# First four blocks of the output weights: high parts made on GpSimd behind the last projection instead of on ScalarE

## The chip, the cores and the metric

The kernel runs on one core of a Trainium2 chip. Its time is the device time of one execution in microseconds (us). Before the change it is 2118.35 us, the median of 3 runs (2117.65 to 2119.77).

## What is computed

One inference step of one encoder layer, for 1024 new frames of a prompt and 32 of a running stream (1056 rows together), width 1024, all in float32:

```
x = x + 0.5 * SwiGLU_1(rms(x))
h = rms(x);  proj = h @ w_in            # 256 conv + 8 heads x 64 forgetting attention + 4 heads x 64 memory attention
y_mem = softmax(rms(q) @ mk.T * 0.125) @ mv     # 256 memory tokens; mk, mv from rms(mem) @ w_mem_kv, or a cache
x = x + concat(y_conv, y_fox, y_mem) @ w_out
x = x + 0.5 * SwiGLU_2(rms(x));  x = rms_final(x)
```

The change touches only how `w_out` (1024 x 1024) is prepared, and it sits beside the computation of the last two heads of `y_mem`.

## The kernel before

**Products in three passes.** TensorE multiplies in a format (fp32r) with fewer mantissa bits than float32. To keep float32 accuracy every operand is split into a high part, which is a copy rounded to that format, and a low part, which is the difference between the original and the high part. A product is then high*high + high*low + low*high, the three matmuls of `split3` (L271, L272, L273). So each weight block of 128 x 1024 costs one copy (high part) and one subtraction (low part) before TensorE may use it.

**Stages.** FFN 1, norm, gated convolution (2 units), four pairs of heads of the forgetting attention ("fox"), two pairs of heads of the memory attention ("mem"), output product, FFN 2, final norm. Each engine has its own instruction queue, written out in program order; nothing is reordered at run time, and engines wait for each other by semaphores that count upwards.

**One pair of heads (`attend`).** TensorE computes the projections (for a memory pair five: three chunks of the queries, keys, values; the values are last; each adds one to the semaphore `A["proj"]`). ScalarE squares them, VectorE and ScalarE form the reciprocal root of the mean square of each head (`rstd` on VectorE, L1460 to L1464, with Newton steps), and VectorE scales (L1918). The normed queries and keys are then split: ScalarE makes high parts (L1304, L1296), VectorE the low parts of the queries (`q_lo`, L1941), a second, shifted copy of the keys' high parts (`k_parts`, a cast, L1928) and the keys' low parts (L1933). TensorE then makes rough scores (L2329), VectorE takes their row maxima (`smax`, L1957). With the maxima TensorE makes the exact scores (`keyed`, L2375 and L2376), ScalarE the exponentials (`exps`, L1344), TensorE weighs the values with them (`weigh`, L2407), and ScalarE and VectorE divide by the sums and write the mixed rows (L1352, L1354, L1965 to L1972).

**Weights of a pair.** SyncE loads three raw blocks into the four slots of `w_raw` once the previous pair's low parts are made. GpSimd (`split_in`, L914 and L897) makes both parts of them for the next pair: a copy, then the subtraction, three times. It starts this when the pair's last projection is done and when `A["kdve"]` says that VectorE is through with `k_parts` of that pair.

**Output weights.** After the last pair's weights are split, SyncE loads the first four blocks of `w_out` into `w_raw` (L791). They wait there for the high and low tiles `w_hi`, `w_lo`, which the last projection still reads. ScalarE copies the high parts, `w_out_hi(b)` at L1260, one behind each of the first four exponentials of the last pair; GpSimd makes the low parts at L956 as they come. For blocks 4 to 7, whose loads go into the same slots once a low part is done, ScalarE makes the high parts (L1263) after all values are weighed, together with the high parts of the mixed rows (`mix_hi`, L1272), and VectorE makes the low parts of the mixed rows (`mix_lo`, L1899). The output product (`out_product`) goes over blocks 0 to 3 first, then 4 to 6, then 7.

Of the kernel before, what the change touches and what calls it, by code (L numbers as in the profile page):

```python
# [16 lines left out]
F32 = mybir.dt.float32  # L17
F32R = mybir.dt.float32r
BF16 = mybir.dt.bfloat16
ACT = mybir.ActivationFunctionType  # L20
# [11 lines left out]
def hybrid_step(nc, i, o):  # L32
# [12 lines left out]
    KT = D // P  # L45
# [18 lines left out]
    with ctx:  # L64
        def sb(name, shape, dt=F32, scope=ctx):
            return scope.enter_context(nc.sbuf_tensor(name, shape, dt))

        def sem(name):
            return ctx.enter_context(nc.semaphore(name))
# [7 lines left out]
        raw = sb("w_raw", [P, 4, KT * P])  # L77
# [7 lines left out]
        whi = sb("w_hi", [P, 4, KT * P], F32R)  # L85
        wlo = sb("w_lo", [P, 4, KT * P], F32R)
# [119 lines left out]
        woh = sb("w_out_hi", [P, 4, D], F32R, es)  # L206
        wol = sb("w_out_lo", [P, 4, D], F32R, es)
# [22 lines left out]
        def semaphores(tag, names):  # L230

            return {n: sem(f"{tag}_{n}") for n in names.split()}
# [11 lines left out]
        A = semaphores("att", "ck_loaded cv_loaded minusF_loaded proj squares sums rough nrm vcopied cturned past khi kdve "  # L244
                       "qhi qlo tturned tcopied scores smax mturned mcopied keyed expd pv rough_sum mixed stored")
        s_init = sem("attention_constants")
        MIX = semaphores("mix", "stored loaded0 loaded1 loaded2 hi lo")
        OUT = semaphores("w_out", "loaded0 loaded1 loaded2 loaded3 hi lo done resid")
        s_xkeep, s_xback = sem("x_kept"), sem("x_back")
        mp = semaphores("memprep", "loaded scaled act dve turned hi lo")  # L250
        fin = semaphores("final", "turned dve act gain stored_a stored_b stored_c")
# [4 lines left out]
        NG = len(ATTEND)  # L256
# [4 lines left out]
        w_in, w_out = i["w_in"][0], i["w_out"][0]  # L261
# [25 lines left out]
        def span(kind, n):  # L287

            what, _, c = PROJ[kind][n]
            return (0, NMEM) if kind == "mem" and what != "q" else CHUNKS[c]  # L290
# [90 lines left out]
        NPROJ = {k: len(PROJ[k]) for k in PROJ}  # L381
# [4 lines left out]
        NB = {k: len(BLOCKS[k]) for k in BLOCKS}  # L386
# [3 lines left out]
        def upto(counts, g):  # L390

            return sum(counts[k] for k, _ in ATTEND[:g])
# [157 lines left out]
        def _(sp):  # L550
# [13 lines left out]
            def load_gate(u):  # L564
                load_pair(WG[RUNS[u][0]], RUNS[u][1], 0, FFN["gate_loaded"])

            def load_up(u):
                load_pair(WU[RUNS[u][0]], RUNS[u][1], 2, FFN["up_loaded"])
# [221 lines left out]
            def load_w_out(b):  # L790
                sp.dma_start(raw[:, b % 4, :], w_out[b * P:(b + 1) * P, :]).then_inc(OUT[f"loaded{b % 4}"], 16)  # L791

# [38 lines left out]
            for b in range(4, 7):  # L831
                sp.wait_ge(OUT["lo"], b - 3)
                load_w_out(b)
            for b in range(3, 7):
                sp.wait_ge(MIX["lo"], b - 2)
                sp.dma_start(mst[:, b % 3, :], mix_rows[b]).then_inc(MIX[f"loaded{b % 3}"], 16)
            sp.wait_ge(OUT["lo"], 4)
            load_w_out(7)
            sp.wait_ge(A["pv"], upto(NB, NG))
            sp.wait_ge(A["stored"], upto(NSTORED, NG))  # L840
            sp.dma_start(xT[:, :, :], x_spill).then_inc(s_xback, 16)
            sp.wait_ge(OUT["lo"], 6)
            load_gate(NU)
            sp.wait_ge(OUT["lo"], KT)
            load_up(NU)
            sp.wait_ge(OUT["resid"], 24)
            for z in (1, 0):
# [14 lines left out]
        def _(pool):  # L862
# [42 lines left out]
            def split_in(v):  # L905

                if MIXER[v - 1][0] == "conv":
                    pool.wait_ge(CONVS["proj"], 9 * v)
                else:
                    pool.wait_ge(A["proj"], upto(NPROJ, v - ITER["conv"]))  # L910
                    pool.wait_ge(A["kdve"], 4 * upto(NKP, v - ITER["conv"]))
                pool.wait_ge(W["loaded"], 48 * v + 48)
                for b in range(3):
                    pool.tensor_copy(whi[:, w_slot(v, b), :], raw[:, b, :]).then_inc(W["hi"], 1)  # L914
                    w_lo(v, b)
# [29 lines left out]
            for v in range(ITER["conv"] + 1, len(MIXER)):  # L945
# [4 lines left out]
                        pool.tensor_tensor(meml[:, ks, :], memf[h], memh[:, ks, :].bitcast(F32), ALU.subtract)\  # L950
                            .then_inc(mp["lo"], 1)
                split_in(v)
            for b in range(KT):
                pool.wait_ge(OUT["hi"], b + 1)
                h, l = (whi, wlo) if b < 4 else (woh, wol)
                pool.tensor_tensor(l[:, b % 4, :], raw[:, b % 4, :], h[:, b % 4, :].bitcast(F32), ALU.subtract)\  # L956
                    .then_inc(OUT["lo"], 1)
            ffn(1)

# [2 lines left out]
        def _(act):  # L962
# [291 lines left out]

            def w_out_hi(b):

                act.wait_ge(OUT[f"loaded{b % 4}"], 16 * (b // 4) + 16)
                if b < 4:
                    act.wait_ge(A["proj"], upto(NPROJ, NG))
                    act.activation(whi[:, b, :], raw[:, b, :], ACT.Copy).then_inc(OUT["hi"], 1)  # L1260
                else:
                    act.wait_ge(A["pv"], upto(NB, NG))
                    act.activation(woh[:, b - 4, :], raw[:, b - 4, :], ACT.Copy).then_inc(OUT["hi"], 1)  # L1263

            def mix_hi(b):
                if b < KT - 1:
                    act.wait_ge(MIX[f"loaded{b % 3}"], 16 * (b // 3) + 16)
                    src = mst[:, b % 3, :]
                else:
                    act.wait_ge(A["mixed"], 18 * NG)  # L1270
                    src = mixf[:, :]
                act.activation(hh[:, b, :], src, ACT.Copy).then_inc(MIX["hi"], 1)  # L1272

            def attend(g):
# [32 lines left out]
                def tokens(q):  # L1307
                    what, t0, nt, b, at = TT[kind][q]
                    act.wait_ge(A["tturned"], tt0 + max(x for x, y in enumerate(TT[kind]) if y[0] == what and y[3] == b) + 1)
                    n = tile_rows(kind, t0)  # L1310
                    src = PS[0:n, 512 * b + at:512 * b + at + nt * P].rearrange("p (t n) -> p t n", t=nt)
                    if what == "k":
                        act.activation(ktok[0:n, t0:t0 + nt, :], src, ACT.Copy).then_inc(A["tcopied"], 1)
                        return
                    for j in range(PAIR):
                        mm = act.activation(VO[0:n, t0:t0 + nt, j, half_rows(j)], src[:, :, half_rows(j)], ACT.Copy)
                    mm.then_inc(A["tcopied"], 1)
# [15 lines left out]
                def exps(n):  # L1333
                    j, kc, kr, vo, q0, w = BLOCKS[kind][n][0:6]
                    act.wait_ge(A["keyed"], b0 + n + 1)
                    if b0 + n >= 4:
                        act.wait_ge(A["pv"], b0 + n - 3)
                    dst = PRT[0:kr, (b0 + n) % 4, 0:w]
                    src = bank(SBANK[n % 3], w, kr)
                    if kind == "fox":  # L1340
                        act.activation(dst, src, ACT.Exp, bias=Ftok[0:kr, vo, it * PAIR + j:it * PAIR + j + 1])\
                            .then_inc(A["expd"], 1)
                    else:
                        act.activation(dst, src, ACT.Exp).then_inc(A["expd"], 1)  # L1344

                def sum_rough(x):
                    n, j, b, w, s = PARTS[kind][x]
                    r = half_rows(1 - j)
                    act.wait_ge(A["pv"], b0 + n + 1)
                    act.wait_ge(A["mixed"], 18 * g + 3 * x)  # L1350
                    at = 2 * (6 * g + x)
                    act.activation(lr[r, 0:w], bank(b, w)[r], ACT.Ln).then_inc(A["rough_sum"], 1)  # L1352
                    act.wait_ge(A["rough_sum"], at + 1)
                    act.activation(lr[r, 0:w], lr[r, 0:w], ACT.Exp, scale=-1.0).then_inc(A["rough_sum"], 1)  # L1354

                def v_copy(n):
                    s, w = span(kind, n)
                    act.wait_ge(A["proj"], proj0 + n + 1)
                    act.activation(vT[:, s:s + w], bank(PBANK[kind][n], w), ACT.Copy).then_inc(A["vcopied"], 1)
# [45 lines left out]
                last = g == NG - 1  # L1405
                done = 0
                for n in range(NB[kind]):
                    exps(n)
                    if kind == "fox" and n == max(V_BEHIND):
                        v_copy(8)  # L1410
                    if kind == "fox" and n == V_TURNED:
                        tokens(5)
                        tokens(6)
                    if done < 6 and n >= PARTS[kind][done][0] + 3:
                        sum_rough(done)
                        done += 1
                    for h in range(2):
                        if n == TURN2[kind][h]:
                            maxima(3 + h)
                    if last and n < 4:  # L1420
                        w_out_hi(n)
                    if last and 5 <= n < 9:
                        mix_hi(n - 5)
                for x in range(done, 6):
# [1123 lines left out]
```

## Time and profile before

| | |
|---|---|
| median of 3 runs | 2118.35 us (2117.65 to 2119.77) |
| profiled execution, time | 2121.49 us |
| profiled execution, span from first to last instruction | 2119.7 us |
| mean granted TensorE clock | 0.985 of 2.4 GHz |
| TensorE busy | 2045.4 us, 96% of the span |
| VectorE busy | 1307.6 us, 62% |
| ScalarE busy | 999.2 us, 47% |
| GpSimd busy | 437.3 us, 21% |

A timeline row gives the start of an instruction in us from the span's start, its duration in us, the engine, the line of the kernel, the operation, output and inputs with their shapes, how many such instructions are merged into the row ("x2"), and in brackets how long the engine was idle before it and what it then waited for. PE is TensorE, DVE VectorE, ACT ScalarE, POOL GpSimd, SPq the queue of SyncE. An instruction that waits for a semaphore has not started; one that has started but can't proceed for another reason shows a longer duration. The tensor `banks` is PSUM; all other tiles named here are in SBUF. Ends of matmuls are modelled.

### The profile page before, as it was taken

How to read it: one execution, taken by the hardware profiler on the slowest of the kernel's cores; microseconds unless marked ns; L12 is line 12 of the kernel's file. 1: busy time of each engine (PE TensorE's matmuls, PEld its weight loads, DVE VectorE, ACT ScalarE, POOL GpSimd, SP SyncE). 2: the span in 40 equal slices, each digit the busy share in tenths (PEclk: the TensorE clock that was granted, in tenths of full speed). 3: DMA queues.
4: the chain of work that ended last, by engine and by line, in shares of the span. 5: the costliest groups of instructions: out<-in, count | busy, mean ns of one | idle time of the engine just before them, and what ended most of it. 6: DMA issues, size and time to landing. Idle time of an engine off the chain costs nothing. (4 is left out here: it accounts for less than half of the span.)

```text
span 2119.7 us, 35783 instructions
## 1 busy us (share of the span) xinstructions
PE 2045.4 (96%) x14090; PEld 1945.3 (92%) x14090; DVE 1307.6 (62%) x2099; ACT 999.2 (47%) x1698; POOL 437.3 (21%) x213
## 2 busy tenths in 40 slices
PE   5999999999999999999999889989999999999998
PEld 5999999999999999786876668989999999999997
DVE  7999557983425754654645555499975589723323
ACT  6556344554434431565455553165553456533323
POOL 0000000005666642101011212000000000166662
PEclk8999999999999999999999989999999999999999
DMA  6544324545755436321120135054542355475742
GB/s 226 136 144 131 91 72 144 166 136 188 241 195 176 140 120 44 99 65 46 51 76 24 51 114 176 1 162 142 147 114 71 91 168 160 133 271 174 241 140 112
DMA packets 296917, 274.52 MB, mean 130 GB/s; under 512 B 29928, under 2 KB 238952, under 8 KB 296496
## 3 DMA queue, kind: packets, MB, share of 16 engines
q1 hardware_dynamic: 296752, 272.25, 43.1%
q8 instruction: 113, 1.85, 0.4%
q14 instruction: 52, 0.43, 0.1%
HBM read 222.41 MB, written 49.80 MB: 128 GB/s over the span
## 5 line engine op out<-in xcount | busy, mean ns | idle before, releaser
L271 PE MATMUL banks<-hforms_hi,w_hi 128*128 128x264 f32 x2112 | 601.5, 285 | 15.9 <-DVE hforms_lo L1664 12.7
L272 PE MATMUL banks<-hforms_lo,w_hi 128*128 128x264 f32 x2112 | 601.8, 285 | 0.0
L273 PE MATMUL banks<-hforms_hi,w_lo 128*128 128x264 f32 x2112 | 600.6, 284 | 0.0
L889 POOL TENSOR_TENSOR w_lo<-w_raw,w_hi 128x1024 fp32r<-128x1024 f32 x132 | 322.0, 2443 | 1207.2 <-ACT w_hi L1093 1207.2
L271 PEld LDWEIGHTS banks<-hforms_hi,w_hi 128*128 128x128 f32 x2112 | 398.3, 189 | 18.9 <-issue 14.4
L273 PEld LDWEIGHTS banks<-hforms_hi,w_lo 128*128 128x128 f32 x2112 | 397.7, 188 | 0.0
L272 PEld LDWEIGHTS banks<-hforms_lo,w_hi 128*128 128x128 f32 x2112 | 397.3, 188 | 0.1
L271 PE MATMUL banks<-acts_a,w_hi 128*128 128x352 f32 x960 | 309.9, 323 | 0.0
L273 PE MATMUL banks<-acts_a,w_lo 128*128 128x352 f32 x960 | 309.2, 322 | 0.0
L272 PE MATMUL banks<-acts_a,w_hi 128*128 128x352 f32 x960 | 309.0, 322 | 0.0
L1093 ACT ACTIVATE w_hi<-w_raw 128x1024 fp32r<-128x1024 f32 x132 | 139.5, 1058 | 283.1 <-PE banks L273 260.8
L271 PE MATMUL banks<-h_hi,w_hi 128*128 128x352 f32 x576 | 198.8, 345 | 5.1 <-DVE vT L1891 3.0
L273 PE MATMUL banks<-h_hi,w_lo 128*128 128x352 f32 x576 | 186.4, 324 | 0.0
L272 PE MATMUL banks<-h_lo,w_hi 128*128 128x352 f32 x576 | 186.2, 323 | 0.0
L271 PEld LDWEIGHTS banks<-acts_a,w_hi 128*128 128x128 f32 x960 | 180.3, 188 | 0.2
L272 PEld LDWEIGHTS banks<-acts_a,w_hi 128*128 128x128 f32 x960 | 180.3, 188 | 0.2
L273 PEld LDWEIGHTS banks<-acts_a,w_lo 128*128 128x128 f32 x960 | 180.2, 188 | 0.0
L1027 ACT ACTIVATE w_hi<-w_raw 128x512 fp32r<-128x512 f32 x228 | 142.7, 626 | 56.4 <-PE banks L273 54.8
L1027 ACT ACTIVATE w_hi<-w_sums 128x1024 fp32r<-128x1024 f32 x112 | 118.7, 1059 | 85.1 <-PE banks L273 77.8
L1558 DVE TENSOR_TENSOR w_lo<-w_raw,w_hi 128x512 fp32r<-128x512 f32 x228 | 156.1, 685 | 0.2
L1692 DVE TENSOR_TENSOR acts_a<-acts_f,acts_a 128x704 fp32r<-128x704 f32 x60 | 107.1, 1796 | 59.6 <-ACT acts_a L1081 59.6
L1567 DVE TENSOR_TENSOR w_lo<-w_sums,w_hi 128x1024 fp32r<-128x1024 f32 x112 | 136.5, 1219 | 0.3
(266 smaller groups left out, 3582.0 us busy)
## 6 DMA issues: line engine op xcount, KB each, us to landing
w_raw<-in_w_ffn_down SPq DMA_DIRECT2D x132, 512.0 KB, 3.8
w_raw<-in_w_ffn_gate SPq DMA_DIRECT2D x76, 512.0 KB, 5.3
w_raw<-in_w_ffn_up SPq DMA_DIRECT2D x76, 512.0 KB, 5.1
act_rows<-act_f SPq DMA_DIRECT2D x44, 528.0 KB, 2.9
acts_f<-act_rows SPq DMA_DIRECT2D x66, 352.0 KB, 4.1
w_raw<-in_w_in SPq DMA_DIRECT2D x20, 512.0 KB, 5.8
x_spill<-xT SPq DMA_DIRECT2D x4, 2112.0 KB, 8.5
xT<-x_spill SPq DMA_DIRECT2D x6, 1408.0 KB, 9.2
```

What stands on the lines that cost most here:

```text
L271: eng.matmul(out, w_hi, x_hi, start=first, stop=False, skip_group_check=added)
L272: eng.matmul(out, w_hi, x_lo, start=False, stop=False, skip_group_check=added)
L273: return eng.matmul(out, w_lo, x_hi, start=False, stop=last, skip_group_check=added)
L889: pool.tensor_tensor(wlo[:, wd_slot(e), :], raw[:, wd_slot(e), :], whi[:, wd_slot(e), :].bitcast(F32), ALU.subtract)\
L1027: act.activation(slots(whi, wxh, G[q], n), src, ACT.Copy).then_inc(f[f"{which}_hi"], 1)
L1093: act.activation(whi[:, wd_slot(e), :], raw[:, wd_slot(e), :], ACT.Copy).then_inc(f["wd_hi"], 1)
L1558: dve.tensor_tensor(slots(wlo, wxl, slot, 1), r[:, at:at + 1, :], slots(whi, wxh, slot, 1).bitcast(F32), ALU.subtract).then_inc(f[f"{which ...
L1567: dve.tensor_tensor(slots(wlo, wxl, slot, 2), SS[:, 2 * part:2 * part + 2, :], slots(whi, wxh, slot, 2).bitcast(F32), ALU.subtract)\
L1692: dve.tensor_tensor(acts(p)[:, 1, :, :], astg[:, m % 4, :, :], acts(p)[:, 0, :, :].bitcast(F32), ALU.subtract).then_inc(f["act_lo"], 1)
```

## The change

ScalarE no longer makes the high parts of blocks 0 to 3; the calls of `w_out_hi` between the exponentials go. GpSimd makes them: it waits until the last projection of the last pair is done (`A["proj"]`) and until a block is loaded, copies it to `w_hi` and then subtracts, block after block. It does not wait for `A["kdve"]`. A new semaphore, `hi_early`, counts these copies. Blocks 4 to 7 are made as before, with the count of `OUT["hi"]` now starting at block 4.

```diff
-            for b in range(KT):
-                pool.wait_ge(OUT["hi"], b + 1)
-                h, l = (whi, wlo) if b < 4 else (woh, wol)
-                pool.tensor_tensor(l[:, b % 4, :], raw[:, b % 4, :], h[:, b % 4, :].bitcast(F32), ALU.subtract)\
+            pool.wait_ge(A["proj"], upto(NPROJ, NG))
+            for b in range(4):
+                pool.wait_ge(OUT[f"loaded{b}"], 16)
+                pool.tensor_copy(whi[:, b, :], raw[:, b, :]).then_inc(OUT["hi_early"], 1)
+                pool.wait_ge(OUT["hi_early"], b + 1)
+                pool.tensor_tensor(wlo[:, b, :], raw[:, b, :], whi[:, b, :].bitcast(F32), ALU.subtract)\
+                    .then_inc(OUT["lo"], 1)
+            for b in range(4, KT):
+                pool.wait_ge(OUT["hi"], b - 3)
+                pool.tensor_tensor(wol[:, b % 4, :], raw[:, b % 4, :], woh[:, b % 4, :].bitcast(F32), ALU.subtract)\
                     .then_inc(OUT["lo"], 1)
...
-                act.wait_ge(OUT[f"loaded{b % 4}"], 16 * (b // 4) + 16)
-                if b < 4:
-                    act.wait_ge(A["proj"], upto(NPROJ, NG))
-                    act.activation(whi[:, b, :], raw[:, b, :], ACT.Copy).then_inc(OUT["hi"], 1)
-                else:
-                    act.wait_ge(A["pv"], upto(NB, NG))
-                    act.activation(woh[:, b - 4, :], raw[:, b - 4, :], ACT.Copy).then_inc(OUT["hi"], 1)
+                act.wait_ge(OUT[f"loaded{b % 4}"], 32)
+                act.wait_ge(A["pv"], upto(NB, NG))
+                act.activation(woh[:, b - 4, :], raw[:, b - 4, :], ACT.Copy).then_inc(OUT["hi"], 1)
...
-                    if last and n < 4:
-                        w_out_hi(n)
```

## Rows read from the trace of the kernel before

**Rows 1.** The page: busy us, share of the span and instructions of each engine.
```profile
PE 2045.4 (96%) x14090; PEld 1945.3 (92%) x14090; DVE 1307.6 (62%) x2099; ACT 999.2 (47%) x1698; POOL 437.3 (21%) x213
```

**Rows 2.** Timeline (start us, us, what [idle before]), TensorE, last two pairs.
```profile
1209.56 1.15 PE L2407 MATMUL banks<-probsT,v_and_ones 128*128 128x512 f32 x2
...
1248.04 0.28 PE L273 MATMUL banks<-memT_hi,w_lo 128*128 128x256 f32 x1
...
1262.69 1.89 PE L2407 MATMUL banks<-probsT,v_and_ones 128*128 128x512 f32 x2
...
1284.58 0.61 PE L271 MATMUL banks<-h_hi,w_hi 128*128 128x352 f32 x1
```

**Rows 3.** Timeline, VectorE, last pair, around the keys.
```profile
1248.42 0.42 DVE L1460 SCALAR_TENSOR_TENSOR head_rstd<-banks,head_r 128x256 f32<-128x256 f32 x1
1248.88 0.43 DVE L1462 SCALAR_TENSOR_TENSOR head_rstd<-head_rstd,head_r 128x256 f32<-128x256 f32 x1
1249.34 0.43 DVE L1464 SCALAR_TENSOR_TENSOR head_rstd<-head_rstd,head_r 128x256 f32<-128x256 f32 x1
1249.80 0.48 DVE L1918 SCALAR_TENSOR_TENSOR kT<-banks,head_gains,head_rstd 128x256 f32<-128x256 f32 x1
1250.32 1.07 DVE L1941 TENSOR_TENSOR q_hi_lo<-qT,q_hi_lo 64x352 fp32r<-64x352 f32 x2
1251.42 0.87 DVE L1928 CAST k_hi_twice<-kT 64x512 fp32r<-64x512 f32 x2
1252.33 1.41 DVE L1933 TENSOR_TENSOR k_lo_and_one<-kT,k_hi_twice 64x512 fp32r<-64x512 f32 x2
```

**Rows 4.** Timeline, ScalarE, fourth and fifth exponentials of both pairs.
```profile
1211.45 0.60 ACT L1344 ACTIVATE probsT<-banks 128x512 f32<-128x512 f32 x1 [1.05 <-PE banks L2376]
...
1216.61 0.60 ACT L1344 ACTIVATE probsT<-banks 128x512 f32<-128x512 f32 x1 [0.82 <-PE banks L2376]
...
1265.32 0.60 ACT L1344 ACTIVATE probsT<-banks 128x512 f32<-128x512 f32 x1 [0.41 <-PE banks L2376]
...
1269.55 1.04 ACT L1260 ACTIVATE w_hi<-w_raw 128x1024 fp32r<-128x1024 f32 x1
1270.50 0.57 ACT L1344 ACTIVATE probsT<-banks 128x512 f32<-128x512 f32 x1
```

**Rows 5.** Windows: stretch, busy us (count) by engine, PEclk, DMA share, GB/s.
```profile
1244.00:1246.00 2.00, 2.00 (x19) 2.00 (x18) 1.02 (x2) 1.94 (x6) 0.00 (x0) 1.00 0.03 12
...
1262.00:1264.00 2.00, 2.00 (x6) 1.17 (x4) 0.62 (x2) 2.00 (x5) 1.88 (x1) 0.50 0.00 0
```

**Rows 6.** Timeline, SyncE's DMA queue, the first four output-weight blocks.
```profile
1235.68 2.28 SPq L791 DMA_DIRECT2D w_raw<-in_w_out  x4
```

**Rows 7.** Timeline, GpSimd, three places.
```profile
688.88 5.69 POOL L889 TENSOR_TENSOR w_lo<-w_raw,w_hi 128x1024 fp32r<-128x1024 f32 x2
...
825.29 1.30 POOL L914 CAST w_hi<-w_raw 128x1024 fp32r<-128x1024 f32 x1
...
1200.73 1.04 POOL L914 CAST w_hi<-w_raw 128x1024 fp32r<-128x1024 f32 x1 [12.98 <-issue]
1201.85 2.36 POOL L897 TENSOR_TENSOR w_lo<-w_raw,w_hi 128x1024 fp32r<-128x1024 f32 x1
```

**Rows 8.** Timeline, VectorE, beside the first two of these.
```profile
692.24 0.51 DVE L1460 SCALAR_TENSOR_TENSOR norm_rstd<-banks,norm_r 128x352 f32<-128x352 f32 x1
692.78 2.18 DVE L1462 SCALAR_TENSOR_TENSOR norm_rstd<-norm_rstd,norm_r 128x352 f32<-128x352 f32 x1
...
822.93 4.01 DVE L1870 SCALAR_TENSOR_TENSOR qT<-conv_in,conv_weights,qT 128x320 f32<-128x320 f32 x2 [0.72 <-ACT qT L1241]
```

**Rows 9.** Durations (min/median/max ns) of line L1899 by stretch, and of L956.
```profile
L1899 DVE TENSOR_TENSOR h_lo<-mix_again,h_hi x4: 1241/1241/1260, 1275.0 to 1284.6; 128x1056 fp32r<-128x1056 f32 x4
...
L1899 DVE TENSOR_TENSOR h_lo<-mix_again,h_hi x3: 3326/3450/3467, 1291.6 to 1298.2; 128x1056 fp32r<-128x1056 f32 x3
...
L956 POOL TENSOR_TENSOR w_out_lo<-w_raw,w_out_hi x4: 2409/3420/3441, 1291.4 to 1300.5; 128x1024 fp32r<-128x1024 f32 x4
```

More of the change, by code:

```diff
@@ L247, in hybrid_step @@
         MIX = semaphores("mix", "stored loaded0 loaded1 loaded2 hi lo")
-        OUT = semaphores("w_out", "loaded0 loaded1 loaded2 loaded3 hi lo done resid")
+        OUT = semaphores("w_out", "loaded0 loaded1 loaded2 loaded3 hi_early hi lo done resid")
         s_xkeep, s_xback = sem("x_kept"), sem("x_back")
```

## The prediction

> **What bounds the kernel now.** I read the page first: TensorE is busy for 96% of the span, GpSimd for 21% [rows 1]. So GpSimd has room for four more copies, and the kernel gets slower or faster by what moves TensorE's idle time. Where the change sits, the average says little, so I went to the timelines of the last head pair (two memory heads), engine by engine, and beside each to the same place one pair earlier, which has no output weights to split. There TensorE isn't the bound. Its last projection (the values) ends at 1248.04 + 0.28 = 1248.32 [rows 2], and the pair then waits for VectorE: two Newton steps on the reciprocal root (L1462, L1464), the keys (L1918), two low parts of the queries (L1941), two casts of the keys (L1928), two low parts of the keys (L1933). They run with gaps of a few hundredths of a us from 1248.42 to 1252.33 + 1.41 = 1253.74 [rows 3], and the row maxima, which the exponentials need, come after them in VectorE's program. ScalarE and GpSimd are not late here. So the chain is VectorE's from 1248.4 to 1253.7, then an alternation of TensorE, ScalarE and VectorE.
>
> **What is removed: four copies on ScalarE (L1260), 1.05 us each.** Do they hold anything up? The first weighing matmuls start at 1209.56 in the earlier pair and at 1262.69 in the last, 53.13 apart [rows 2]. By the fourth exponential the last pair is later than that: 1265.32 against 1211.45 + 53.13 = 1264.58, so 0.74 lost [rows 4]. But this loss is TensorE's: the first weighing lasts 1.15 us in the earlier pair and 1.89 in the last, again 0.74 [rows 2], because the granted clock is still 0.50 (1.2 GHz) through 1262 to 1264 [rows 5], while in the earlier pair the same instructions, sooner done, show it to be back at 2.4 GHz. The fourth copy is the only one that could bite, since it stands before the fifth exponential: it starts at 1269.55, the exponential at 1270.50, in the earlier pair at 1216.61, which is 53.89 before, against 53.87 for the fourth [rows 4]. The difference, 0.02 us, is what the copies cost. I take a gain of 0.02; its upper bound is the whole 0.74, if I put the clock's share down wrongly.
>
> **What is added: four copies on GpSimd, and the four subtractions start earlier.** GpSimd now waits for the last projection, not for the keys' low parts. The block loads are issued at 1235.68 over 2.28 us and the queues are empty (DMA share 0.03) in 1244 to 1246, so the data is there [rows 5, 6]. So GpSimd starts at about 1248.45. One block takes 1.04 + 2.36 us, the second begun 1.12 after the first [rows 7], so 3.42 a block; alone, four blocks would be 13.7 us, to 1262.1. TensorE first needs a high and a low part at 1284.58, where its output product begins [rows 2], so nothing waits for GpSimd. Its own length costs nothing.
>
> **What it collides with.** This is the term that decides. While GpSimd ran a subtraction without a pause from 688.88 to 694.57, VectorE's L1460 (one input from PSUM) took 0.51 us, but L1462 (both inputs in SBUF, same shape) took 2.18, and its end at 694.96, less some 0.52 of its own, puts its real start near 694.44, 0.13 before GpSimd's record ends [rows 7, 8]. Four h_lo subtractions of VectorE without GpSimd beside them take 1.24 us, three with it 3.33 to 3.47, and GpSimd's own went from 2.41 to 3.42 [rows 9]. 2.4 + 1.24 = 3.6, near to 3.4: the two take strict turns, a whole instruction each. A copy counts too: two L1870 steps took 4.01 us at 822.93, though two free ones of this width, by the 0.51 of L1460, are worth about 1.1, and the GpSimd copy beside them grew from 1.04 to 1.30 [rows 7, 8].
>
> The Trainium skill, page "SBUF — State Buffer", section "Who interferes with whom", states this as a rule: a VectorE instruction with two SBUF inputs, or in a two-port mode, and a GpSimd instruction that reads SBUF block each other for the whole instruction, and its summary advises to move the one off the critical path. By this rule the change is put in the wrong place; the trace agrees, with the 2.18 and 3.4 us above. Without the rule, by busy time alone, the sum would be zero.
>
> Now the turns, one after the other, with 1.04 and 2.36 for GpSimd, hand-over 0.13 or so before a record's end, VectorE's durations from [rows 3]:
> - copy 0 from 1248.45 holds until 1249.35; L1462 ends at 1249.8 instead of 1249.3.
> - subtraction 0 until 1251.85; L1464 ends at 1252.3.
> - L1918 has a PSUM input and passes: 1252.8. Copy 1 until 1253.05; the first L1941 ends at 1253.6.
> - subtraction 1 until 1255.65; the second L1941 ends at 1256.2.
> - copy 2 until 1256.95; the first L1928 ends at 1257.4.
> - subtraction 2 until 1259.45; the second L1928 ends at 1259.9, and TensorE's first scores may start.
> - copy 3 until 1260.65; the first L1933 ends at 1261.35.
> - subtraction 3 until 1263.4; the second L1933 ends at 1264.05.
>
> Before, this was 1253.74: 10.3 us later. Every one of the eight steps waits for one GpSimd instruction. The scores that TensorE makes between 1259.9 and 1264 are covered by the last two steps, the row maxima read PSUM only and aren't slowed, and from there the pair runs as before, only later. No later slack takes this back: the high and low parts of the mixed rows, the loads behind them and the output product all start from this chain.
>
> **Unknown costs, from both sides.** (a) L1928 is a cast with one input; no row shows such a step beside GpSimd. If it isn't blocked, both casts are done by 1257.1, the first L1933 slips in at 1257.8 and the second ends at 1260.5: +6.8 us. If it is, +10.3. The cast's rate (0.87 us for two of 512 columns, under the 1.04 ns a column that two would need at the pace of L1933's 1.41 us) points to a faster mode, so I take it as blocked. The same page of the Trainium skill says that a one-input SBUF cast in its two-port mode contends; no row here shows it, and it alone would leave the sum at +10.3. (b) If VectorE's steps push GpSimd back by their whole length and waits are whole records, the eight GpSimd instructions (13.7) plus the eight steps (4.2) end near 1266.3: +12.5. (c) The clock: 0.74 was lost in this pair by a later rise than one pair before. The dense part starts elsewhere now, so it can be 0.74 less or some 1.5 more; the likeliest is none.
>
> **The sum.** 10.3 − 0.02 = +10.3 us. The profiled execution took 2121.49 us, with a span of 2119.7; its successor should have a span of about 2130.0 and take 2131.8. The median of the runs is 2118.35, 3.1 under the profiled one, and the difference is put on it: 2118.35 + 10.3 = 2128.6 us, 0.49% slower.
>
> **The rivals.**
> 1. *Forecast*, turns with every step blocked: 2128.6. For it: [rows 7 to 9], three separate places that agree. Against: the casts were never seen beside GpSimd.
> 2. *The casts pass*: +6.8, 2125.1. Still slower by 0.32%.
> 3. *Longer turns, or a clock that rises later*: +12.5 to +14, 2130.9 to 2132.4.
> 4. *No collision on the path, so the other side.* If GpSimd really began only once VectorE's chain was over (after 1253.74, as the existing splits do, which wait for the low parts of the keys), or if only one or two steps met it, nothing is lost and ScalarE's relief is all: between 0.02 and 0.74, 2117.6 to 2118.3. It decides from a GpSimd start later than about 1253. Against it: the added wait names the last projection alone, which ends at 1248.32, and the data is there. That the copies just stay where they were isn't possible; the queue order is fixed in the program.
>
> **How the numbers follow.** Chances: forecast 0.66, rival 2 0.13, rival 3 0.11, rival 4 0.10. A comparison of this kernel can tell some 0.2% (4.2 us) from nothing. Rivals 1 to 3 are all above it, but a little of them, say 0.03, falls below through a better clock or shorter turns: slower 0.87, same 0.11, faster 0.02 (rival 4 reaches 0.03% only). The range goes from +6.8 less 0.74, rounded down, 2124.0, to +14, 2132.4; what is left out is rival 4 and some extremes.
>
> **What would show it.** In the new trace: GpSimd's first copy of w_hi from w_raw at about 1248.5, L1464 at about 2.4 us instead of 0.43, the second L1941 at about 2.5 us, the first row maximum of this pair at about 1264 right behind the last L1933, instead of near 1253.8, TensorE idle some 10 us more there, and after it the same distances as before, with the fifth exponential closer to its scores by no more than 0.02. The forecast is wrong if L1464 and L1941 keep their durations, if the casts (L1928) keep 0.43 each while the others wait (then +6.8), or if the delay of the row maxima is there but the output product starts less than 9 us later: then something in the pair had slack that I have not seen.

## The result: 0.5% slower, all of it in the last pair of heads

The changed kernel takes 2131.7 us (median of 4 runs, 2130.29 to 2132.77) against 2119.06 for the kernel before in the same comparison, a ratio of 1.0055 with a 95% interval of 1.0039 to 1.0071. The profiled execution took 2130.96 us with a span of 2129.2, against 2121.49 and 2119.7. The forecast was 2128.6 in a range of 2124.0 to 2132.4.

Cut at instructions that both traces have, the 9.5 us of span are:

| stretch | before | after | difference |
|---|---|---|---|
| start to L1460 on the last pair's keys | 1248.42 | 1246.70 | -1.72 |
| from there to the first row maximum | 5.34 | 15.50 | +10.16 |
| to the first reciprocal of a sum (ScalarE's Ln) | 17.92 | 17.96 | +0.04 |
| to the first matmul of the output product | 12.90 | 12.84 | -0.06 |
| to VectorE's first residual sum behind it | 28.72 | 28.73 | +0.01 |
| to VectorE's last output tile, and the end | 806.4 | 807.5 | +1.07 |

The first and the last line belong to no instruction of the change; they are looked at under the first experiment. The third and fourth agree closely, but not because the clock was the same in both executions; that too is taken up below. The second line is the change. VectorE's timeline of the kernel after, the answer to [rows 3] (columns as there):

```profile
1246.70 0.42 DVE L1460 SCALAR_TENSOR_TENSOR head_rstd<-banks,head_r 128x256 f32<-128x256 f32 x1
1247.16 0.82 DVE L1462 SCALAR_TENSOR_TENSOR head_rstd<-head_rstd,head_r 128x256 f32<-128x256 f32 x1
1248.01 2.44 DVE L1464 SCALAR_TENSOR_TENSOR head_rstd<-head_rstd,head_r 128x256 f32<-128x256 f32 x1
1250.49 0.48 DVE L1918 SCALAR_TENSOR_TENSOR kT<-banks,head_gains,head_rstd 128x256 f32<-128x256 f32 x1
1251.01 3.30 DVE L1941 TENSOR_TENSOR q_hi_lo<-qT,q_hi_lo 64x352 fp32r<-64x352 f32 x2
1254.34 3.63 DVE L1928 CAST k_hi_twice<-kT 64x512 fp32r<-64x512 f32 x2
1258.00 4.16 DVE L1933 TENSOR_TENSOR k_lo_and_one<-kT,k_hi_twice 64x512 fp32r<-64x512 f32 x2
1262.20 1.74 DVE L1957 TENSOR_REDUCE row_max<-banks 32x1 f32<-32x256 f32 x5
```

L1460 and L1918, which read PSUM, keep 0.42 and 0.48 us. L1462 went from 0.43 to 0.82, L1464 from 0.43 to 2.44, the two L1941 from 1.07 to 3.30, the two casts from 0.87 to 3.63, the two keys' low parts from 1.41 to 4.16. VectorE is hardly idle here (gaps of a few hundredths of a us), it is inside instructions that don't get on. GpSimd's timeline beside it, the answer to the last of [rows 7] (L956 is the copy, L958 the subtraction):

```profile
1246.66 1.04 POOL L956 CAST w_hi<-w_raw 128x1024 fp32r<-128x1024 f32 x1 [35.25 <-PE banks L273]
1247.78 2.40 POOL L958 TENSOR_TENSOR w_lo<-w_raw,w_hi 128x1024 fp32r<-128x1024 f32 x1
1250.12 1.23 POOL L956 CAST w_hi<-w_raw 128x1024 fp32r<-128x1024 f32 x1
1251.43 2.50 POOL L958 TENSOR_TENSOR w_lo<-w_raw,w_hi 128x1024 fp32r<-128x1024 f32 x1
1253.88 1.33 POOL L956 CAST w_hi<-w_raw 128x1024 fp32r<-128x1024 f32 x1
1255.29 2.40 POOL L958 TENSOR_TENSOR w_lo<-w_raw,w_hi 128x1024 fp32r<-128x1024 f32 x1
1257.64 1.24 POOL L956 CAST w_hi<-w_raw 128x1024 fp32r<-128x1024 f32 x1
1258.95 2.66 POOL L958 TENSOR_TENSOR w_lo<-w_raw,w_hi 128x1024 fp32r<-128x1024 f32 x1
```

GpSimd starts 0.04 us ahead of L1460, with the last projection, and its second to fourth copies take 1.23 to 1.33 us instead of 1.04: each side pushes the other, but not equally. Each VectorE step waits until the GpSimd instruction that is under way is over, which costs it 0.2 to 0.7 us behind a copy and 2.0 us behind a subtraction. GpSimd's eight instructions take 14.95 us from 1246.66 to 1261.61, 1.2 more than the 13.74 they take in the guarded kernel below, where nothing is in their way.

What ScalarE's relief is worth is read at the fifth exponential. ScalarE and TensorE (last scores ahead of it, and the first matmul of the output product) in the kernel after:

```profile
1277.99 0.60 ACT L1346 ACTIVATE probsT<-banks 128x512 f32<-128x512 f32 x1 [0.86 <-PE banks L2376]
```

```profile
1277.53 0.43 PE L2376 MATMUL banks<-q_hi_and_max,k_lo_and_one 128*128 128x512 f32 x1
...
1293.00 0.73 PE L271 MATMUL banks<-h_hi,w_hi 128*128 128x352 f32 x1
```

and TensorE's last scores ahead of the same exponential in the kernel before, which began at 1270.50 [rows 4]:

```profile
1270.04 0.40 PE L2376 MATMUL banks<-q_hi_and_max,k_lo_and_one 128*128 128x512 f32 x1
```

Before, the exponential starts 0.46 us behind the start of those scores, with an output-weight copy just ahead of it; after, without the copy, 1277.99 - 1277.53 = 0.46. So this copy held up this exponential by nothing that can be read. Whether the first three copies delayed the scores themselves can't be read from these two executions, since TensorE's clock differs between them; the run with two blocks early settles it.

### The profile page after: what moved, and what is told of

It is laid out like the page before. It is cut to its first block and busy times, and to the rows that moved or that the text cites. A ratio compares the mean times of both kernels' runs of the same rounds, so it can differ in the third digit from the quotient of the medians.

```text
span 2129.2 us, 35780 instructions
## 1 busy us (share of the span) xinstructions
PE 2044.3 (96%) x14090; PEld 1945.5 (91%) x14090; DVE 1310.9 (62%) x2099; ACT 995.7 (47%) x1694; POOL 444.0 (21%) x217
## 5 line engine op out<-in xcount | busy, mean ns | idle before, releaser
L271 PE MATMUL banks<-hforms_hi,w_hi 128*128 128x264 f32 x2112 | 602.1, 285 | 16.3 <-DVE hforms_lo L1664 13.6
```

The lines of the kernel that those rows point to most:

```text
L271: eng.matmul(out, w_hi, x_hi, start=first, stop=False, skip_group_check=added)
```

## The experiments

The stretches of the table above, in all kernels. "To row max" is the second line, "to Ln" the third, "to product" the fourth, in us of the profiled execution:

| kernel | to row max | to Ln | to product | span | ratio to before (95%) |
|---|---|---|---|---|---|
| before | 5.34 | 17.92 | 12.90 | 2119.7 | |
| after, first run | 15.50 | 17.96 | 12.84 | 2129.2 | 1.0055 (1.0039 to 1.0071) |
| after, again (e0) | 15.51 | 15.85 | 12.81 | 2128.8 | 1.0050 (1.0036 to 1.0064) |
| guard (e1) | 5.33 | 15.86 | 12.97 | 2119.6 | 1.0004 (0.9995 to 1.0013) |
| copies early only (e2b) | 7.37 | 17.93 | 12.84 | 2121.6 | one execution |
| halves (e3) | 9.53 | 15.70 | 12.88 | 2123.0 | 1.0016 (1.0007 to 1.0025) |
| two blocks (e4b) | 9.99 | 17.90 | 12.93 | 2125.1 | one execution |
| fills (e5b) | 6.51 | 16.71 | 12.97 | 2119.3 | one execution |
| mixed rows early (e6) | 5.34 | 17.84 | 9.72 | 2115.4 | 0.9986 (0.9977 to 0.9995) |
| the same on the kernel before (e7b) | 5.33 | 19.31 | 9.73 | 2121.3 | 0.9996 (0.9987 to 1.0006) |

### The changed kernel once more

> The changed kernel once more, unaltered, to size its loss with more runs and to see in a second trace what besides the last head pair moves. In the first trace the time from L1460 on the keys to the first row maximum of the last pair grew from 5.34 to 15.50 us, +10.16, and the rest of the 9.5 us of span is the clock elsewhere: -1.72 ahead of the pair, +1.03 behind it. Theory (turns at the SBUF port, only there): +10.2 in that stretch again to within 0.2; the two other shifts change size or sign, since they belong to no instruction of the change; ratio of medians 1.0048, that is +10.2 us. Rival (a second cost of the change outside that stretch, some 2 us, which the medians +12.6 suggest): the shift behind the pair is there again with the same sign and size, ratio 1.006.

The median of 5 runs is 2130.74 against 2120.82 for 27 runs of the kernel before, which is 9.9 us more; the ratio with its interval is 1.0050 (1.0036 to 1.0064), or +10.6 us. The stretch is 15.51 us again, to 0.01, and behind the pair it takes 801.08 us from the residual sum to the last output tile, like the kernel before with 801.09, where the first run had 802.12. So the +1.03 was no cost of the change, and the rival falls. The first line of the table changes its sign: L1460 starts at 1249.53 here, 1.11 later than in the kernel before, where the first run had it 1.72 earlier (over the ten traces, whose programs are the same up to the last pair, it lies between 1246.70 and 1252.09). What scatters within the pair is TensorE's clock: the stretch to Ln is 15.85 us here and 17.96 in the first run of the same program. The windows (columns as in [rows 5]) of the first run, and then of this one:

```profile
1268.00:1272.00 4.00, 4.00 (x13) 2.96 (x13) 1.51 (x4) 1.79 (x3) 0.00 (x0) 0.63 0.00 0
...
1276.00:1280.00 4.00, 3.33 (x11) 1.86 (x10) 0.00 (x0) 1.25 (x3) 0.00 (x0) 0.72 0.00 0
```

```profile
1268.00:1272.00 4.00, 3.32 (x14) 2.10 (x13) 1.50 (x5) 1.90 (x4) 0.00 (x0) 0.72 0.00 0
...
1276.00:1280.00 4.00, 2.28 (x13) 1.29 (x13) 0.27 (x1) 1.49 (x3) 0.00 (x0) 1.00 0.00 0
```

The first row maximum is at 1262.20 in the first run and at 1265.04 in this one, so the same clock reading stands for a later place of the pair in the first. Counted from there, the granted clock stays at 0.50 (1.2 GHz) for the first 8 us of the first run, comes back to 1.00 (2.4 GHz) by 10 us and falls a second time, to 0.50 in 16 to 18 us; in this run it is back between 4 and 6 us and stays at 1.00 until the first Ln. That is 2 us between two executions of one program.

### The guard: GpSimd waits for VectorE's chain

```diff
             pool.wait_ge(A["proj"], upto(NPROJ, NG))
+            pool.wait_ge(A["kdve"], 4 * upto(NKP, NG))
             for b in range(4):
```

> The changed kernel with one wait more: GpSimd begins its four copies and subtractions only when VectorE has finished the low parts of the keys. Theory (all of the loss is the collision of GpSimd with VectorE's chain, and ScalarE's relief is worth 0.02): 5.34 us from L1460 to the first row maximum, as before the change, the fifth exponential no more than 0.1 closer to its scores, ratio to the kernel before 1.000 within the interval (2118 to 2120 us). Rival (the loss comes with the earlier loads of blocks 4 to 6 or with GpSimd's new work as such): a good part of 10 us stays. Second rival (ScalarE's copies did hold up the exponentials by 0.74): 0.7 us less than the kernel before between the first row maximum and the output product (30.1 instead of 30.8).

The stretch is back at 5.33 us, the ratio is 1.0004 (0.9995 to 1.0013). VectorE's last keys and first row maximum, and GpSimd's first copy, in this kernel:

```profile
1254.30 1.41 DVE L1934 TENSOR_TENSOR k_lo_and_one<-kT,k_hi_twice 64x512 fp32r<-64x512 f32 x2
1255.74 1.74 DVE L1958 TENSOR_REDUCE row_max<-banks 32x1 f32<-32x256 f32 x5
```

```profile
1255.83 1.04 POOL L957 CAST w_hi<-w_raw 128x1024 fp32r<-128x1024 f32 x1 [42.45 <-DVE k_lo_and_one L1934]
```

The two L1933 (now L1934) take 1.41 us again. The same copies and subtractions, begun 5.42 us behind L1460 instead of 0.04 ahead of it, cost nothing. The loads of blocks 4 to 6, which follow the subtractions, start at 1259.33 here and at 1264.52 in the kernel before, so they are earlier here too, and cost nothing. So neither GpSimd's work nor the earlier loads are a cause; where GpSimd starts is.

From the first row maximum to the product it takes 28.83 us. That is 2.0 less than in the kernel before, but the clock is back early here, as in e0 (28.66 us, likewise without ScalarE's copies), so this says nothing on what the copies cost; and the ratio's interval, -1 to +2.8 us, leaves room for a gain of 0.74.

### Half-length instructions

```diff
-                pool.tensor_copy(whi[:, b, :], raw[:, b, :]).then_inc(OUT["hi_early"], 1)
-                pool.wait_ge(OUT["hi_early"], b + 1)
-                pool.tensor_tensor(wlo[:, b, :], raw[:, b, :], whi[:, b, :].bitcast(F32), ALU.subtract)\
-                    .then_inc(OUT["lo"], 1)
+                for h in range(2):
+                    c = slice(512 * h, 512 * h + 512)
+                    pool.tensor_copy(whi[:, b, c], raw[:, b, c]).then_inc(OUT["hi_early"], 1)
+                for h in range(2):
+                    c = slice(512 * h, 512 * h + 512)
+                    pool.wait_ge(OUT["hi_early"], 2 * b + h + 1)
+                    lo = pool.tensor_tensor(wlo[:, b, c], raw[:, b, c], whi[:, b, c].bitcast(F32), ALU.subtract)
+                lo.then_inc(OUT["lo"], 1)
```

> The changed kernel with every one of GpSimd's eight instructions cut into two of 512 columns (two copies, two subtractions a block): the same work, the same start. Theory (strict turns: each of VectorE's eight steps waits for one whole GpSimd instruction, whatever its length): steps wait for 4 half copies and 4 half subtractions, so the stretch from L1460 to the first row maximum is about 10.2 us, +4.8 against before, and the time about 2124. Rival (the port is shared by bandwidth, or VectorE is served last: what counts is GpSimd's total work of 13.7 us): the stretch stays at 15 us or more, time about 2130.

VectorE in this kernel (L1466 and L1468 are the former L1462 and L1464, L1945, L1932 and L1937 the former L1941, L1928 and L1933):

```profile
1250.67 0.42 DVE L1466 SCALAR_TENSOR_TENSOR head_rstd<-head_rstd,head_r 128x256 f32<-128x256 f32 x1
1251.13 0.71 DVE L1468 SCALAR_TENSOR_TENSOR head_rstd<-head_rstd,head_r 128x256 f32<-128x256 f32 x1
...
1252.39 2.47 DVE L1945 TENSOR_TENSOR q_hi_lo<-qT,q_hi_lo 64x352 fp32r<-64x352 f32 x2
1254.89 1.47 DVE L1932 CAST k_hi_twice<-kT 64x512 fp32r<-64x512 f32 x2
1256.39 3.32 DVE L1937 TENSOR_TENSOR k_lo_and_one<-kT,k_hi_twice 64x512 fp32r<-64x512 f32 x2
1259.74 1.74 DVE L1961 TENSOR_REDUCE row_max<-banks 32x1 f32<-32x256 f32 x5
```

The stretch is 9.53 us, 4.2 above the kernel before instead of 10.2, with the same work by the same engine from the same moment. So GpSimd's total doesn't count, the length of one instruction does. The forecast was 10.2, and 9.53 is 0.7 less. The first half copy was over when the first step came (L1466 keeps 0.42), so seven steps waited and not eight, which is worth about a half copy, some 0.6 us. The ratio is 1.0016, +3.4 us.

### Only the copies early

```diff
                 pool.tensor_copy(whi[:, b, :], raw[:, b, :]).then_inc(OUT["hi_early"], 1)
+            pool.wait_ge(A["kdve"], 4 * upto(NKP, NG))
+            for b in range(4):
                 pool.wait_ge(OUT["hi_early"], b + 1)
                 pool.tensor_tensor(wlo[:, b, :], raw[:, b, :], whi[:, b, :].bitcast(F32), ALU.subtract)\
```

> The changed kernel with GpSimd's four copies where they are and its four subtractions only after VectorE's keys are done. Theory (strict turns, a copy of 1.04 us blocks a step like a subtraction does): L1462, L1464 and both L1941 wait for one copy each, then the way is free; 7.8 us from L1460 to the first row maximum, +2.5 against the kernel before. Rival (only the two-input subtraction takes the port, a copy doesn't): 5.3 us. Second rival (the whole of the added work, 4.2 us, lands on the chain): 9.5 us.

VectorE in this kernel (lines shifted by 2: L1464, L1466, L1943, L1930, L1959 are the former L1462, L1464, L1941, L1928, L1957):

```profile
1247.75 0.82 DVE L1464 SCALAR_TENSOR_TENSOR head_rstd<-head_rstd,head_r 128x256 f32<-128x256 f32 x1
1248.61 1.14 DVE L1466 SCALAR_TENSOR_TENSOR head_rstd<-head_rstd,head_r 128x256 f32<-128x256 f32 x1
...
1250.29 2.00 DVE L1943 TENSOR_TENSOR q_hi_lo<-qT,q_hi_lo 64x352 fp32r<-64x352 f32 x2
1252.32 0.88 DVE L1930 CAST k_hi_twice<-kT 64x512 fp32r<-64x512 f32 x2
...
1254.66 1.74 DVE L1959 TENSOR_REDUCE row_max<-banks 32x1 f32<-32x256 f32 x5
```

7.37 us, so +2.0: four steps wait for a copy each (0.82 and 1.14 instead of 0.43, 2.00 instead of 1.07 for two), the casts behind them are free. A GpSimd copy, with its one input, blocks too. The forecast was +2.5; the waits came out 0.1 us shorter each.

### Two blocks early, two late

```diff
                 pool.wait_ge(OUT[f"loaded{b}"], 16)
+                if b == 2:
+                    pool.wait_ge(A["kdve"], 4 * upto(NKP, NG))
```

> The changed kernel with only two of the four blocks ahead of VectorE's keys: GpSimd waits for their low parts before the third. Theory: the four steps up to the second L1941 wait as in the changed kernel, the casts and the keys' low parts are free; 10.0 us from L1460 to the first row maximum (7.6 to the end of L1941 as in the changed kernel, then 2.3 as in the kernel before), +4.6. Rival (the casts and low parts were the dear ones, or the delay comes with the whole block of work): well off 10, 7.5 or less or 12 or more.

VectorE (L1943, L1930 and L1959 as in the last kernel):

```profile
1253.52 3.31 DVE L1943 TENSOR_TENSOR q_hi_lo<-qT,q_hi_lo 64x352 fp32r<-64x352 f32 x2
1256.85 0.87 DVE L1930 CAST k_hi_twice<-kT 64x512 fp32r<-64x512 f32 x2
...
1259.20 1.74 DVE L1959 TENSOR_REDUCE row_max<-banks 32x1 f32<-32x256 f32 x5
```

9.99 us against a forecast of 10.0. The two L1943 take 3.31 us as in the changed kernel, the casts 0.87 as in the kernel before: the price is paid step by step by whoever runs beside GpSimd, and ends with it.

This run also settles what ScalarE's four copies cost, because its clock behaves as in the trace of the kernel before: counted from the first row maximum, both are at 0.50 until 10 us and at 1.00 from 12 us until the first Ln, and this kernel has no copies between the exponentials. TensorE's first weighing, and the fifth exponential:

```profile
1268.12 1.89 PE L2409 MATMUL banks<-probsT,v_and_ones 128*128 128x512 f32 x2
```

```profile
1275.89 0.60 ACT L1348 ACTIVATE probsT<-banks 128x512 f32<-128x512 f32 x1 [0.82 <-PE banks L2378]
```

The weighing takes 1.89 us, as in the kernel before [rows 2], without any copy: so the 0.74 us were the clock's. The fifth exponential starts 16.69 us behind the first row maximum, with the copies 16.74, and the first Ln 17.90 against 17.92. At this clock the copies cost 0.02 us. No trace has one copy in each slot with the clock back early. There the exponentials stand closer together (the fourth is 9.5 us behind the row maximum in e0, 11.5 here), and it could be more; the medians of e1 bound it to about 1 us.

### GpSimd that only writes

```diff
+            for b in range(8):
+                t = (whi, wlo)[b % 2]
+                pool.memset(t[:, b // 2, :].bitcast(F32), 0.0).then_inc(OUT["hi_early"], 1)
+            pool.wait_ge(A["kdve"], 4 * upto(NKP, NG))
+            pool.wait_ge(OUT["hi_early"], 8)
+            for b in range(4):
                 pool.tensor_copy(whi[:, b, :], raw[:, b, :]).then_inc(OUT["hi_early"], 1)
```

> The changed kernel, but behind the last projection GpSimd first only writes: eight fills of 1024 columns (some 0.95 us each, 7.3 us in all) into the tiles for the high and low parts, which the real copies and subtractions overwrite after VectorE's keys are done. Theory A (what blocks is GpSimd's reading of SBUF beside a second SBUF input): L1464, L1941 and L1933 keep 0.43, 0.52 and 0.7 us; only the casts L1928, if they also need the second write path, wait for up to one fill each: 5.3 to 7.0 us from L1460 to the first row maximum. Theory B (any GpSimd instruction blocks every two-input step): each of some seven steps waits for one fill of 0.9: 9 us or more.

VectorE (L1470, L1947, L1934 and L1939 are the former L1464, L1941, L1928 and L1933), then GpSimd's fills before and beside the casts:

```profile
1247.92 0.42 DVE L1470 SCALAR_TENSOR_TENSOR head_rstd<-head_rstd,head_r 128x256 f32<-128x256 f32 x1
...
1248.89 1.07 DVE L1947 TENSOR_TENSOR q_hi_lo<-qT,q_hi_lo 64x352 fp32r<-64x352 f32 x2
1250.00 2.05 DVE L1934 CAST k_hi_twice<-kT 64x512 fp32r<-64x512 f32 x2
1252.07 1.41 DVE L1939 TENSOR_TENSOR k_lo_and_one<-kT,k_hi_twice 64x512 fp32r<-64x512 f32 x2
```

```profile
1248.74 0.96 POOL L958 MEMSET w_hi<- 128x1024 f32 x1
...
1250.53 1.23 POOL L958 MEMSET w_hi<- 128x1024 f32 x1
1251.71 1.22 POOL L958 MEMSET w_lo<- 128x1024 f32 x1
```

6.51 us, theory A. The steps with two SBUF inputs keep 0.42, 1.07 and 1.41 us while fills run, and only the casts are held up, 2.05 us instead of 0.87, and hold up two fills in turn (1.23 and 1.22 us instead of 0.96). The Trainium skill, page "SBUF — State Buffer", section "Who interferes with whom", says the same: two SBUF inputs contend with a GpSimd instruction that reads SBUF, not with one that only writes it, and a cast in a two-port mode contends with either. The trace agrees, with 1.07 us for two L1947 beside fills and 2.00 beside copies.

### Mixed rows into the freed slots

In the guarded kernel ScalarE has nothing behind the first exponentials. Its copies of the mixed rows (the high parts of blocks 0 to 2 of the output product's other operand) move there, and VectorE makes their low parts before the steps that need the sums.

```diff
-                    if last and 5 <= n < 9:
-                        mix_hi(n - 5)
+                    if last and n < 3:
+                        mix_hi(n)
+                    if last and n == 8:
+                        mix_hi(3)
...
+                if g == NG - 1:
+                    for x in range(3):
+                        mix_lo(x)
                 for x in range(6):
                     mixed(x)
-                    if g == NG - 1 and x < 4:
+                    if g == NG - 1 and x == 3:
                         mix_lo(x)
```

> The guarded kernel (GpSimd waits for the keys' low parts), and the slots behind the first three exponentials, which the output-weight copies left free on ScalarE, now hold the high parts of the first three mixed rows (they stood behind exponentials 6 to 8); VectorE makes their low parts right after the row maxima, where it idles about 6 us, instead of between the steps that write the mixed rows. The earlier pair, with none of this work, needs 10.6 us from the first reciprocal of a sum (ScalarE's Ln) to the first matmul behind the pair, the last pair 12.8. Theory (these copies and low parts stand in the alternation of ScalarE and VectorE that ends the pair): 1.5 to 2.3 us less there, time 0.1% under the kernel before, so not told apart by the medians but by the trace. Rival (they are hidden too): 12.8 stays and nothing moves.

ScalarE around the first two exponentials and the first Ln, VectorE's three low parts, and TensorE's first matmul of the product:

```profile
1260.10 1.09 ACT L1275 ACTIVATE h_hi<-mix_again 128x1056 fp32r<-128x1056 f32 x1
1261.09 0.58 ACT L1347 ACTIVATE probsT<-banks 128x512 f32<-128x512 f32 x1
...
1270.71 0.59 ACT L1355 ACTIVATE sum_r<-banks 64x512 f32<-64x512 f32 x1
...
1271.99 0.60 ACT L1347 ACTIVATE probsT<-banks 128x512 f32<-128x512 f32 x1
```

```profile
1266.12 4.03 DVE L1902 TENSOR_TENSOR h_lo<-mix_again,h_hi 128x1056 fp32r<-128x1056 f32 x3
```

```profile
1280.43 0.43 PE L271 MATMUL banks<-h_hi,w_hi 128*128 128x352 f32 x1 [0.93 <-DVE mix_f L1975]
```

The copy of 1.09 us fits in ahead of the second exponential at 1261.09, and behind the first Ln and its partner (L1357, the exponential that makes the reciprocal) the next exponential follows at once, at 1271.99. The low parts (4.03 us for three) fit ahead of VectorE's first use of a reciprocal. From the first Ln to the product it takes 1280.43 - 1270.71 = 9.72 us instead of 12.90, 3.2 less, more than the 1.5 to 2.3 of the forecast, and now TensorE has nothing left to do when the product may start (0.93 us idle). The median is 2117.47 (11 runs) against 2120.82, ratio 0.9986 (0.9977 to 0.9995): faster than both kernels. Where the 3.2 us lie can be read from the timelines of the kernel before and of this one. From the first Ln to the third it takes 10.01 us before and 7.34 here: of the ScalarE copies that are gone two stood on this path, about 1.0 us each, and there is no wait of 0.69 us for the reload of the fourth mixed row, which here is asked for earlier. From the third Ln to the product it takes 2.89 and 2.38, since no low part of 1.24 us stands before VectorE's steps any more. The forecast had counted copies and low parts only, not the reload; no run tries the parts one by one.

### The same without GpSimd's copies

The diff is the last one, on the kernel before, so ScalarE has both an output-weight copy and a mixed-row copy behind each of the first three exponentials.

> The kernel before (output-weight copies on ScalarE behind the first four exponentials) with the mixed rows' high and low parts moved forward as in the run that gained: high parts 0 to 2 now stand behind those same copies, behind exponentials 0 to 2. It asks whether that gain needs GpSimd to make the output weights. Theory (it does: the slots behind the first exponentials hold one copy of 1.05 us with 0.02 us lost, and a second 1.08 us beside it delays the next exponential): the stretch from the first row maximum to the first reciprocal of a sum grows by 1.5 to 3 us, which eats most of the 3.2 us that the stretch behind it loses; ratio near 0.9995. Rival (there is room for both, GpSimd adds nothing): the first stretch grows by less than 0.5, ratio 0.9986 as there.

ScalarE behind the first exponential:

```profile
1264.15 1.06 ACT L1260 ACTIVATE w_hi<-w_raw 128x1024 fp32r<-128x1024 f32 x1
1265.12 1.07 ACT L1272 ACTIVATE h_hi<-mix_again 128x1056 fp32r<-128x1056 f32 x1
1266.09 0.58 ACT L1344 ACTIVATE probsT<-banks 128x512 f32<-128x512 f32 x1
```

Two copies, 1264.15 to 1266.19, and the next exponential starts at 1266.09, 2.56 us behind the one before, where in e6 it was 1.61. The stretch to Ln is 19.31 us, 1.4 more than the kernel before, which had the late clock. Here the clock is back between 4 and 6 us behind the row maximum, as in e0 and e1, and against their 15.86 the loss is 3.4; but it falls again, to 0.50 from 16 us on, ahead of the first Ln, so a part of the 3.4 may be the clock's. The forecast of 1.5 to 3 us didn't say at which clock, and the two readings lie on either side of it. The stretch behind is 9.73, as in e6. Ratio 0.9996 (0.9987 to 1.0006), forecast 0.9995. So the slots behind the first exponentials held one copy each for 0.02 us (with the late clock) and don't hold two. There is a second effect here: VectorE's three low parts of the mixed rows run beside GpSimd's subtractions and take 9.00 us instead of the 4.03 of e6. They are over 0.2 us before the first sum needs VectorE, so this collision just misses the path.

GpSimd's taking over the output-weight copies is worth nothing that was measured by itself (e1). Once something that stands on the path is moved into the slots, it is worth 1.5 us by the stretches from row maximum to product (27.56 in e6, 29.04 in e7b, at different clocks) and 2 us by the ratios (0.9986 against 0.9996, whose intervals overlap). So its size is known only roughly.

## Why the prediction was right, point by point

**The chain.** The prediction put the path of the last pair on VectorE from the last projection to the row maxima. The delay there came out at the output product undiminished. From row maximum to product it takes 30.82 us before and 30.80 after, but that these two agree so well is luck: the clock came back at different times in them and fell once more in the second. The pairs with the same clock show it properly: 28.66 in e0 and 28.83 in the guarded kernel, one with the delay of 10.2 us and one without; 30.83 in e4b, which was 4.65 us late, and 30.82 before.

**The turns.** Forecast and measurement of the steps, in us behind the start of L1460:

| end of | forecast | measured |
|---|---|---|
| L1462 | 1.4 | 1.28 |
| L1464 | 3.9 | 3.75 |
| second L1941 | 7.8 | 7.61 |
| second L1928 | 11.5 | 11.27 |
| second L1933 | 15.6 | 15.46 |

The sum was +10.3, the trace has +10.16. Three rows from other places of the trace [rows 7 to 9] were enough for it, because they gave the rule (in turns, each VectorE step behind the GpSimd instruction under way) and not only a slowdown factor.

**The casts.** This was the unknown with the largest effect, 3.5 us. They are blocked: 3.63 us for two, and e5b shows that they are even beside a fill. The rival with +6.8 falls. One figure of the argument for it doesn't come out of its row: L1933's 1.41 us for two of 512 columns are 1.38 ns a column and not 1.04. The cast's 0.85 ns is under both, so the step stands.

**ScalarE's relief.** Forecast 0.02, and 0.02 at the first Ln between e4b and the kernel before, which have the same clock; no gain in the medians of e1. The 0.74 us by which the last pair lagged behind the pair before it were the clock's, as said: in e4b, without the copies, the first weighing takes 1.89 us too.

**No collision on the path.** This rival needed GpSimd to start after about 1253. It started 0.04 us ahead of L1460. The guard builds just this case, and it gives what the rival said for it, no change.

**Longer turns.** The third rival let VectorE's steps push GpSimd back by their whole length, 4.2 us, for +12.5. GpSimd was pushed by 1.2 us and the stretch grew by 10.16, so this mechanism falls, although the measured time, 2131.7, lies in the 2130.9 to 2132.4 that this rival gave. Only the traces tell the two apart here.

**The size.** The measured median is 3.1 us above the forecast of 2128.6. It is inside the range by 0.7 us, and one of the four runs (2132.77) is above the range; that much is luck. The forecast added 10.3 to a median of 3 runs, 2118.35. Over 27 later runs the kernel before has 2120.82, so that base was low by some 2 us, and the forecast time with it. The difference was +12.6 in the first comparison of 4 runs each, and is +10.6 in the one with more runs. The allowance for the clock, 0.74 us less to 1.5 more, was too narrow on the lower side: in e0 the stretch to Ln is 2.1 us shorter than in the kernel before.

## What to carry to other kernels

When work moves to GpSimd, look at what VectorE does at that moment: beside a chain of short VectorE steps with two SBUF inputs, or casts, each step waits until the GpSimd instruction under way is over. The price goes with the number of steps and the length of an instruction, however idle both engines look in the averages. The product of the two overstates it, since part of an instruction is over when a step comes: 10.2 us were lost beside 13.6 us of instructions (four blocks), 4.7 beside 6.8 (two blocks) and 2.0 beside 4.2 (four copies). Start such work when VectorE is in steps that read PSUM (L1460, L1918 and L1957 kept their times beside GpSimd) or is off the path, or, where it can't wait, cut it into shorter instructions (10.2 us became 4.2). And taking copies off an engine whose slots were free gained nothing here until something from the path was put into the freed slots.

## What the runs showed of the hardware that was not expected

The turns hold to 0.2 us over eight steps, and none of the eight gets through without a wait. They are not even: VectorE lost 10.2 us in them and GpSimd 1.2. A GpSimd fill, which reads nothing, leaves VectorE's two-input steps alone (0.42 and 1.07 us) and blocks only its SBUF-to-SBUF casts (2.05 for 0.87). And the granted clock makes a stretch of 18 us, in which TensorE works in pieces, 15.7 to 18.0 us long in seven executions (after, e0, e1, e2b, e3, e4b, e5b) that have the same work on TensorE and ScalarE there; a difference of less than 2 us in such a stretch says nothing before the clock of both runs is looked at. Where two runs have the same course of the clock, the stretch agrees to 0.03 us (15.85 and 15.86; 17.96 and 17.93; 17.92 and 17.90).
